# The first layer's opening: modulation matrix in four quarters between the k-v and q blocks, and the norm's root taken with tokens on partitions

## What was changed

The 16 blocks of the first modulation matrix become 512 x 256 blocks, four to a quarter; a quarter gives shift and scale for two of the eight channel groups. TensorE's order becomes: quarter 0, k-v 0, quarter 1, q 0, k-v 1, quarter 2, q 1, k-v 2, quarter 3, q 2, k-v 3, q 3, and the transfers are issued in nearly that order. The squares are summed with tokens on partitions, straight from the loaded `x`, so that a root of three numbers per partition is taken; `x` is scaled there (`xn`), and `xn` is transposed too (24 transposes). Of the 24 transposes of `x`, half stay at the front and half go behind the first pooling block. The product that turns a modulation row into columns is issued in 16 pieces of 32 columns instead of 4 of 128, once for each quarter, and also at the other three places where it is used. Cut to its core:

```diff
-            out += [(0, "mod1", i) for i in FIRST_HALF] + run(0, "kvd", 2) + run(0, "q", 2)
-            out += run(0, "kvd", 2, 2) + run(0, "q", 2, 2)
+            out += run(0, "mod1", 4) + run(0, "kvd", 1) + run(0, "mod1", 4, 4) + run(0, "q", 1)
+            for kq in range(1, 4):
+                out += run(0, "kvd", 1, kq) + run(0, "q", 1, kq)
...
+            def quarter_weights(i):
+
+                k0, c0 = (i % 2) * 512, (i % 4 // 2) * 1024 + (i // 4) * 256
+                return w_mod_r[k0:k0 + 512, c0:c0 + 256].rearrange("(k p) n -> p k n", p=P)
...
                 if l == 0:
                     kvd_in(0)
+                    for i in range(4, 8):
+                        quarter_in(i)
+                    q_in(0)
                     kvd_in(1)
-                    early_in(range(EARLY_FIRST))
-                    q_in(0)
                     q_in(1)
-                    early_in(range(EARLY_FIRST, len(EARLY)))
+                    early_in(range(4))
                     kvd_in(2)
+                    early_in(range(4, 8))
+                    q_in(2)
                     kvd_in(3)
-                    q_in(2)
                     q_in(3)
...
+            def turned(dst, src, k):
+
+                for t in range(TT):
+                    ins = nc.tensor.transpose(dst[:, tm_cols(t)], src[:, t, tm_cols(k)], ident)
+                return ins
+
             pe.wait_ge(const_loaded, 16)
-            pe.wait_ge(x_loaded, 32)
-            for k in range(KT):
-                if k >= 4:
-                    pe.wait_ge(x_mlp, k - 3)
-                for t in range(TT):
-                    last = nc.tensor.transpose(bank[k % 4][:, tm_cols(t)], xbuf[:, t, tm_cols(k)], ident)
-                last.then_inc(xtrans, 1)
-                if k == 3:
-                    pe.wait_ge(cond_loaded, 32)
-                    nc.tensor.transpose(aux[:, 0:16], crow, ident[0:16, 0:16]).then_inc(ctrans, 1)
-            pe.wait_ge(x_mlp, KT)
-            pe.wait_ge(csil_ready, 1)
+            pe.wait_ge(cond_loaded, 32)
+            nc.tensor.transpose(aux[:, 0:16], crow, ident[0:16, 0:16]).then_inc(ctrans, 1)
+            pe.wait_ge(prompt_loaded, 16)
+            pe.wait_ge(sample_loaded, 16)
+            for k, dst in enumerate((bank[0], bank[1], bank[2], seg_ps[:, 0, :])):
+                turned(dst, xbuf, k).then_inc(xtrans, 1)
             pe.wait_ge(c4_ready, 2)
...
+                def quarter_products(i, weights):
+
+                    dst = (claim((0, "mod1", 0)) if i == 0 else bank[BANKS[0, "mod1", 0][0]])[:]
+                    w = weights.rearrange("p (k n) -> p k n", k=4)
+                    n, s, kh = i // 4, i % 4 // 2, i % 2
+                    for k in range(4):
+                        a = 60 * (4 * kh + k) + 28 - 4 * n
+                        ins = nc.tensor.matmul(dst[32 * k:32 * k + 32, s * 256:s * 256 + 256], c4[:, a:a + 32], w[:, k, :],
+                                               start=i == 0, stop=i >= 12, skip_group_check=True)
+                    return ins
+
+                def quarter_mod(i):
+
+                    u = UNIT[0, "mod1", i]
+                    pe.wait_ge(raw_loaded[u % RAW], LOADS[u])
+                    quarter_products(i, raw[u % RAW]).then_inc(gemm_step, 1)
...
                     pe.wait_ge(modrow_ready, of * 2 + part + 1)
                     for j in range(4):
-                        ins = nc.tensor.matmul(aux[:, at + 2 * n * j:at + 2 * n * (j + 1)], modrows[of, part][:, tm_cols(j)],
-                                               comb[:, 0:2 * n], start=True, stop=True, skip_group_check=True)
+                        for a in range(0, P, 32):
+                            ins = nc.tensor.matmul(aux[a:a + 32, at + 2 * n * j:at + 2 * n * (j + 1)],
+                                                   modrows[of, part][:, j * P + a:j * P + a + 32], comb[:, 0:2 * n], start=True,
+                                                   stop=True, skip_group_check=True)
                     ins.then_inc(modcol_done, 1)
 
-                def half_columns():
-
-                    pe.wait_ge(half_row, 1)
+                def quarter_columns(n):
+
+                    if n < 3:
+                        pe.wait_ge(quarter_row, n + 1)
+                    else:
+                        pe.wait_ge(modrow_ready, 1)
+                    if n:
+                        pe.wait_ge(quarter_modc, n)
                     for j in range(4):
-                        ins = nc.tensor.matmul(aux[:, 384 + 8 * j:392 + 8 * j], modrows[0, 0][:, tm_cols(j)], comb[:, 0:8],
-                                               start=True, stop=True, skip_group_check=True)
-                    ins.then_inc(half_col, 1)
+                        at = 384 + 8 * n + 2 * j
+                        for a in range(0, P, 32):
+                            ins = nc.tensor.matmul(aux[a:a + 32, at:at + 2], modrows[0, 0][:, j * P + a:j * P + a + 32],
+                                                   comb[:, 2 * n:2 * n + 2], start=True, stop=True, skip_group_check=True)
+                    ins.then_inc(modcol_done if n == 3 else quarter_col, 1)
...
-                    for n, i in enumerate(FIRST_HALF):
-                        if n == FIRST_STATS:
-                            stats(0, 0, (KT - 1,))
-                            row_transposes(0)
-                        gemm_mod(0, "mod1", i)
-                    half_columns()
+                    for i in range(3):
+                        quarter_mod(i)
+                    pe.wait_ge(xn_ready, 3)
+                    for k, dst in enumerate((seg_ps[:, 1, :], ybank, bank[0], bank[1])):
+                        if k >= 2:
+                            pe.wait_ge(x_mlp, k - 1)
+                        turned(dst, xn, k).then_inc(xn_trans, 1)
+                    row_transposes(0)
+                    quarter_mod(3)
+                    for k, dst in enumerate((bank[2], seg_ps[:, 0, :], seg_ps[:, 1, :], ybank), 4):
+                        if k < 6:
+                            pe.wait_ge(x_mlp, k - 1)
+                        else:
+                            pe.wait_ge(xn_act, k - 5)
+                        turned(dst, xn, k).then_inc(xn_trans, 1)
+                    quarter_columns(0)
                 else:
                     pe.wait_ge(late_loaded, 16 * LATE)
                     for e in range(LATE):
 
                 def early_products(places):
 
+                    pe.wait_ge(early_loaded[places[0] // 4], 64)
                     for e in places:
-                        pe.wait_ge(early_loaded[e], 16)
-                        ins = mod_products(0, "mod1", EARLY[e], early_w[e])
-                    return ins
-
-                def first_columns():
-
-                    pe.wait_ge(half_modc, 1)
-                    mod_columns(0, 0)
+                        ins = quarter_products(EARLY[e], early_w[e])
+                    ins.then_inc(mods_done, 1)
 
                 if l == 0:
-                    early_products(range(EARLY_AHEAD))
+                    pe.wait_ge(xn_act, 3)
+                    pe.wait_ge(xn_dve, 2)
                     gemm_tm("kvd", 0, KVD_COLS, rows=0)
-                    early_products(range(EARLY_AHEAD, EARLY_BETWEEN))
-                    gemm_tm("kvd", 1, KVD_COLS, rows=2)
-                    early_products(range(EARLY_BETWEEN, len(EARLY))).then_inc(mods_done, 1)
-                    gemm_tm("q", 0, 512, first_columns)
-                    gemm_tm("q", 1, 512)
-                    for kq in (2, 3):
+                    for i in range(4, 8):
+                        quarter_mod(i)
+                    pe.wait_ge(xn_act, 4)
+                    pe.wait_ge(xn_dve, 4)
+                    gemm_tm("q", 0, 512, lambda: quarter_columns(1))
+                    for kq in range(1, 4):
                         gemm_tm("kvd", kq, KVD_COLS, rows=2 * kq)
-                    for kq in (2, 3):
-                        gemm_tm("q", kq, 512)
+                        if kq < 3:
+                            early_products(range(4 * kq - 4, 4 * kq))
+                        gemm_tm("q", kq, 512, (lambda: quarter_columns(kq + 1)) if kq < 3 else None)
...
+                    if l == 0 and (name, i) == RAW_AFTER:
+                        pe.wait_ge(qkv_ready, 6)
+                        pe.wait_ge(modc_ready, 1)
+                        for k, dst in enumerate((seg_ps[:, 0, :], seg_ps[:, 1, :], ybank, aux), 4):
+                            turned(dst, xbuf, k).then_inc(xtrans, 1)
...
+            act.wait_ge(c4_ready, 1)
+            nc.scalar.activation(small[:, 107:108], c4[:, 0:1], ACT.Silu)
+            for t, loaded in ((0, prompt_loaded), (1, sample_loaded)):
+                act.wait_ge(loaded, 16)
+                nc.scalar.activation(xn[:, t, :], xbuf[:, t, :], ACT.Square, accum_out=xss[:, t:t + 1]).then_inc(xss_act, 1)
+            act.wait_ge(ctrans, 1)
```

(224 more changed lines are left out.)

75 lines of the change are left out of this document (27 added, 48 removed).

## What the kernel has to compute

```python
def layer(x, cvec, p, ctx):
    sh1, sc1, g1, sh2, sc2, g2 = modulation(cvec, p['w_mod'], p['b_mod'])   # silu(cvec) @ w_mod + b_mod, in 6 chunks
    h = rmsnorm(x, p['norm1_g']) * (1.0 + sc1) + sh1
    mix, ctx_tensors = token_mixers(h, p, ctx)      # begins with h @ w_in, whose columns feed all the mixers
    x = x + g1 * mix
    h = rmsnorm(x, p['norm2_g']) * (1.0 + sc2) + sh2
    x = x + g2 * (jnp.square(jax.nn.relu(h @ p['w_mlp1'])) @ p['w_mlp2'])
    return x, ctx_tensors

def rmsnorm(x, g):
    return x * lax.rsqrt(jnp.mean(x * x, axis=-1, keepdims=True) + EPS) * g
```

## The kernel as it stood

| what | value |
|---|---|
| time, median of 3 runs | 1411.14 us (1410.72 to 1411.78) |
| profiled execution: its own time | 1411.4 us |
| profiled execution: span | 1409.6 us |
| TensorE (matmul) busy | 1391.2 us, 99% of the span |
| VectorE busy | 928.6 us, 66% |
| ScalarE busy | 669.5 us, 47% |
| chain that ended last | PE 95%, DMA 2%, DVE 2% |
| data moved, 5 to 40 us after the start | 366 to 390 GB/s in each stretch of 5 us |
| granted TensorE clock, 20 to 25 and 25 to 30 us | 0.82 and 0.84; 1.00 in every other stretch of 5 us up to 80 us |

### Profiler output for the unedited kernel

The page is one execution under the profiler, slowest core; times in us unless marked ns, Lnnn a source line. Parts: engine busy times, 40 slices in busy tenths (PEclk is TensorE's granted clock), DMA queues, the critical chain, the costliest instruction groups (busy, mean ns, idle before and its releaser), DMA issues.

```text
span 1409.6 us, 21236 instructions
## 1 busy us (share of the span) xinstructions
PE 1391.2 (99%) x8369; PEld 1288.5 (91%) x8369; DVE 928.6 (66%) x1531; ACT 669.5 (47%) x1249; POOL 126.0 (9%) x102
## 2 busy tenths in 40 slices
PE   6999999999999999999999999999999999999998
PEld 4889888888999999999988998899889999999998
DVE  6677666775566676767666876688737675656463
ACT  4647554453635424252536575454444453435251
POOL 0001202330001000000010011052200100000000
PEclk9999999999999999999999999999999999999999
DMA  9665427765346677754335432356343434443431
GB/s 357 204 207 174 148 76 239 222 205 172 119 137 225 205 231 271 238 160 149 122 94 179 124 108 87 90 171 203 118 137 114 126 119 124 131 120 128 127 120 45
DMA packets 191193, 222.99 MB, mean 158 GB/s; under 512 B 11262, under 2 KB 156790, under 8 KB 191094
## 3 DMA queue, kind: packets, MB, share of 16 engines
q1 hardware_dynamic: 191094, 221.64, 49.7%
HBM read 217.58 MB, written 4.03 MB: 157 GB/s over the span
## 4 chain that ended last, share of the span: by engine, by line
PE 95%; DMA 2%; DVE 2%; SPq 0%; ACT 0%; issue 0%; POOL 0%; ACTq 0%; DVEq 0%
PE bank L800 26%; PE bank L802 25%; PE bank L801 25%; PE bank L820 2%; PE bank L821 2%; PE bank L822 2%; PE bank L844 1%; PE seg_ps L1008 1%; PE y_ps L1029 1%; DMA dts<-in_w_mod_dram 1%; PE y_ps L1019 1%; PE seg_ps L844 1%; DMA back_rows<-acs_rows 1%; PE y_ps L1128 1%; PE seg_ps L1128 1%; PE seg_ps L956 0%
## 5 line engine op out<-in xcount | busy, mean ns | idle before, releaser
L1702 DVE TENSOR_TENSOR wlo<-raw,whi 128x1024 fp32r<-128x1024 f32 (+1 forms) x288 | 354.9, 1240 | 201.6 <-ACT whi L1264 199.7
L800 PE MATMUL bank<-ahi,whi 128*128 128x384 f32 (+1 forms) x1280 | 445.0, 348 | 0.0
L1264 ACT CAST whi<-raw 128x1024 fp32r<-128x1024 f32 (+1 forms) x288 | 296.2, 1036 | 297.8 <-PE bank L802 207.0
L802 PE MATMUL bank<-ahi,wlo 128*128 128x384 f32 (+1 forms) x1280 | 432.8, 338 | 0.0
L801 PE MATMUL bank<-alo,whi 128*128 128x384 f32 (+1 forms) x1280 | 432.5, 338 | 0.0
L800 PE MATMUL bank<-bhi,whi 128*128 128x384 f32 x768 | 263.1, 343 | 1.6 <-DVE tb L1998 1.6
L802 PE MATMUL bank<-bhi,wlo 128*128 128x384 f32 x768 | 259.5, 338 | 0.0
L801 PE MATMUL bank<-blo,whi 128*128 128x384 f32 x768 | 258.5, 337 | 0.0
L800 PEld LDWEIGHTS bank<-ahi,whi 128*128 128x128 f32 x1280 | 241.8, 189 | 17.9 <-issue 15.7
L801 PEld LDWEIGHTS bank<-alo,whi 128*128 128x128 f32 x1280 | 240.9, 188 | 3.5 <-issue 2.9
L802 PEld LDWEIGHTS bank<-ahi,wlo 128*128 128x128 f32 x1280 | 240.1, 188 | 0.0
(11 more groups left out here) (295 smaller groups left out, 1433.4 us busy)
## 6 DMA issues: line engine op xcount, KB each, us to landing
raw<-in_w_mlp_dram SPq DMA_DIRECT2D x128, 512.0 KB, 3.6
raw<-in_w_in_dram SPq DMA_DIRECT2D x104, 512.0 KB, 3.9
raw<-in_w_mod_dram SPq DMA_DIRECT2D x64, 512.0 KB, 6.2
raw<-in_w_ssd_o_dram SPq DMA_DIRECT2D x16, 512.0 KB, 3.4
raw<-in_w_out_dram SPq DMA_DIRECT2D x16, 512.0 KB, 3.4
arena_g<-in_w_mod_dram SPq DMA_DIRECT2D x13, 512.0 KB, 4.9
arena_s<-in_w_mod_dram SPq DMA_DIRECT2D x12, 512.0 KB, 6.1
ahead_rows<-acs_rows SPq DMA_DIRECT2D x12, 512.0 KB, 5.5
```

The costliest lines, as they stand in the source:

```text
L800: nc.tensor.matmul(dst, uh[:, k, tm_cols(m)], hi[k0 + k], start=first and k == 0, stop=False)
L802: ins = nc.tensor.matmul(dst, ul[:, k, tm_cols(m)], hi[k0 + k], start=False, stop=last and k == 3)
L1264: nc.scalar.copy(dst, src).then_inc(hi_ready, 1)
L1702: nc.vector.tensor_tensor(rest, full, top.bitcast(F32), ALU.subtract).then_inc(lo_ready, 1)
```

## Expected

TensorE was taken to bound the kernel, sharing that role with transfers in the opening. Gap filling and extra work nearly cancel, 12 moved transposes add 2.8 us, the norm's early product saves little: 2 us slower, 1413 us, range 1407 to 1418.

## Timing with the edit

The edit hardly moved the run time (+0.19%).

The changed kernel takes 1413.8 us (median of 16 runs, 1411.6 to 1414.78) beside 1411.22 us for the kernel before on the same chips. The ratio is 1.0019, with a 95% interval of 1.0012 to 1.0027: slower by about 2.6 us. The profiled execution is the slowest of the 16, at 1414.78 us, with a span of 1413.0 us.

The account below looks back on a forecast made before the run.

Parts of the forecast that it names:

- the opening as even: Start to first x-B-C block: gap filling and extra work nearly equal, ending at 59 us, about where it ended before.
- The 12 transposes behind the pooling block: Twelve transposes now behind the pooling block, where TensorE was said to have no idle time: 2.8 us more.
- The k-v start: Opening: first k-v block expected at about 22 us instead of 24.75, after half the data but 24 more transposes.
- The price of a transpose: Transposes in the opening and behind the pooling block, priced at 2.82 us for 12.
- 24 more transposes: Opening: 24 more transposes were said to stand before the first k-v block, at 2.82 us for 12.
- The opening's end: Blocks, column products, reduced clock and waits, counted from the k-v start at 22 us, were to end at 59 us.
- the three column products: Opening, after the k-v start: three column products of about 1 us each on TensorE.
- reduced clock and waits: Opening: an estimated 1 us for reduced clock and waits for the chain from row to columns to h.
- the q blocks: Opening: four q blocks of 4.2 us each, 26.4 us together with four k-v blocks of 2.4 us.
- Four blocks of a quarter: Opening: modulation blocks at 0.53 us each, twelve of them after the k-v start making 6.4 us.
- A column product: Turning a modulation row into columns: about 1 us each, from 0.95 us before the cut into pieces.

## Afterwards

### Why the prediction was right, and where its steps were not

The forecast was 2 us slower, 1413 us; measured were 1413.8 us, 2.6 us slower. That the size came out close is luck. The forecast took the opening as even and put its whole loss on 12 transposes that were moved behind it; these cost little, and the two main causes were not in its sum.

- **The main cause: k-v block 3 comes too late for the engines behind it.** ScalarE's and VectorE's chain (copies of k-v, softplus, q-k norm, convolution) starts when k-v block 3 is done, and the x-B-C stage waits for its end. Before, two q blocks of 4.2 us covered it on TensorE; in the change one does. The kernel before with that exchange alone took 1413.61 us, a ratio of 1.0019 (1.001 to 1.0028), as slow as the whole change. From the first x-B-C block to the place that stood at 86.65 us before, it lost 2.7 us (0.2 us ahead at the one, 2.45 us behind at the other), with waits of 0.74 us for ScalarE's copies out of a bank and 1.16 us for VectorE's low weights. VectorE's q-k norm began at 66.99 instead of 63.95 us there, and at 66.67 us in the changed kernel. The prediction counted TensorE's work in the opening and asked when it ends, not when the other engines can begin.
- **The second cause: a lost look-ahead in layer 1.** The loop that casts weights on ScalarE was rewritten for layer 0, and layer 1's copy of it casts k-v block 3 behind the h rows instead of two blocks ahead. VectorE waits 1.49 us for that cast at 741.9 us, TensorE 1.67 us behind it. With that line put back the changed kernel took 1411.5 us, a ratio of 1.0008 (0.9999 to 1.0017) instead of 1.0019 (1.0012 to 1.0027), and the wait was gone from its trace, with 1.6 us gained at that place. The diff removes this look-ahead (`min(kq + 2, 3) if l else kq`); the prediction has no term for layer 1.
- **The 12 transposes behind the pooling block, put at 2.8 us, held TensorE for 1.2 us and cost about 0.3.** Without them and the copies that follow, the stage behind the opening still lost 2.7 us instead of 3.0, since TensorE then waited 0.75 us longer for VectorE's low weights; the ratio was 1.0014 instead of 1.0019, 0.7 us, with intervals that overlap. The statement that TensorE has no idle time there was true of the kernel before only. With the order of the k-v blocks mended they might cost their whole 1.2 us; no run shows that.
- **The k-v start, put at 22 us, was 19.49 us.** Two things failed in this step. The price of a transpose, 2.82 us for 12, was taken from the first ones of the kernel; the 24 transposes of `xn` ran at six in 0.82 us. And of 24 more transposes ahead of that block, 12 were set off by those of `x` that had moved away.
- **The opening's end, put at 59 us, was 58.17 us**, with errors that cancelled. The block started 2.5 us earlier than forecast, and the three column products were 1.7 us cheaper. Against that, 1 us had been put down for reduced clock and waits: TensorE, after waiting 2.43 us for the low rows of `h`, ran k-v block 0 at a granted clock of 0.50 (1.2 GHz) in 5.0 us instead of 2.4, the other three took 2.87 us each at full clock, 0.28 us of it lost at the wait for the next rows of `h`, and the q blocks came to some 0.7 us more than forecast. In other traces of the same opening the half clock lasted 3.4 instead of 6.8 us, and it ended at 57.08 and 56.75 us. With the 2.43 us filled by products that nothing uses the clock stayed at 1.00, the opening ended at 56.95 us and the kernel took 1412.7 us, which is not clear of the noise. The Trainium skill, in "TensorE: Matmul & The Clock Gate" (Part 1), has it that "the default state is throttled, and activity releases the throttle"; the trace agrees behind the wait, with 0.50 there and 1.00 where it was filled, while for the kernel's first products the profile records 1.00.
- **Four blocks of a quarter, put at 2.1 us, took 1.93 us** at full clock; that term held.
- **A column product, put at 1 us, took 0.43 us in 16 pieces.** In 4 pieces again it takes 0.95 us, and the changed kernel took 1415.49 us, a ratio of 1.0037 instead of 1.0019: this part of the change is worth about 2.5 us, 1.4 us of it in the opening. The Trainium skill, in "TensorEngine Tiling (Array Packing)" (Key Properties), says that different tiles can load weights and multiply in parallel; the 0.43 beside 0.95 us agrees, though no run separates the loads from the products. The prediction left out that the pieces act at three places behind the opening.

The balance from the traces: the opening gains 0.6 us in the profiled run, the stage behind it loses 3.0 us, layer 1's wait loses 1.7 us, and the column products gain about 1.1 us behind the opening (2.5 less 1.4). That is 3.0 us slower, beside 3.4 us in the two profiled spans and 2.6 us in the medians. What is left over of some 0.4 us is not assigned, and the opening's share would be up to 2.0 us with the shorter half clock. The mending of the order in the changed kernel itself was not tried.

### What to carry to other kernels

Before interleaving blocks so that the matrix engine is fed sooner, look up what begins on the other engines when each of these blocks ends, and how much matrix work stood behind it as cover; the block that starts the longest chain belongs first, even where the matrix engine does not care. When a loop shared by two layers is rewritten for one, compare the order of instructions of every engine in the other layer too. Price a row from a stretch at the clock and the phase in which the new work will stand, not from the kernel's first microseconds.

### What the runs showed of the hardware

In the kernel before all 24 transposes of `x`, from 7.38 to 13.1 us, take 0.23 us each (12 in 2.82 and 12 in 2.77 us); in the changed kernel those of `xn`, from 12.9 us on, take about half of that (six in 0.82 us). The profile grants a clock of 1.00 in both stretches, so the granted clock does not tell why the first ones are slow.

The half clock behind TensorE's wait differs from run to run of the same opening: 0.50 from 20 to 25 us with the opening ending at 58.17 us in the changed kernel's profile, 0.66 and 56.75 us in that with layer 1's cast put back.

While the modulation blocks of 256 columns (rows of 1 KB in memory instead of 2 KB) were loaded, less data moved: 331 to 368 GB/s in the stretches of 5 us from 10 to 40 us, where the kernel before has 366 to 387. The order of the transfers changed too, so the shorter rows are not shown to be the cause. TensorE did not wait for them in the changed kernel's profile behind 7.6 us; in three other traces of this opening it waited 0.2 to 0.4 us for one of these blocks at 12 us.
